# Earlier expert picks and a denser output projection in a two-layer diffusion step

**Trace summary.** How to read it: one execution, slowest core, us unless ns; L and a number is a source line. 1 busy time by engine, 2 the same in 40 slices (tenths; PEclk the granted TensorE clock), 3 DMA queues, 4 the chain that set the end, 5 groups by cost and what they waited for, 6 DMA issues and landing times.

```text
span 2594.0 us, 24123 instructions
## 1 busy us (share of the span) xinstructions
PE 2132.0 (82%) x7331; PEld 1115.6 (43%) x7331; DVE 1555.6 (60%) x3943; ACT 673.1 (26%) x1667; POOL 1694.0 (65%) x1565
## 2 busy tenths in 40 slices
PE   6958999977688777788977799998878888677776
PEld 4735655643344332343432465555443434222222
DVE  0155666677557875544565666667567799544444
ACT  1333254132212121314331323532212121211111
POOL 1036676556776667787767567675567777777774
PEclk9969999989899999999999899999989998999999
DMA  9979999999999999999999799999889999999997
GB/s 311 325 247 357 372 395 345 370 323 380 334 395 395 393 395 398 404 398 405 404 398 397 287 395 388 375 365 325 297 323 406 400 384 363 369 396 409 410 409 299
DMA packets 361139, 955.98 MB, mean 369 GB/s; under 512 B 29312, under 2 KB 160916, under 8 KB 360756
## 3 DMA queue, kind: packets, MB, share of 16 engines
q0 software_dynamic: 222048, 807.00, 80.9%
q1 hardware_dynamic: 101780, 103.58, 11.9%
q10 hardware_dynamic: 37184, 43.86, 4.9%
HBM read 951.97 MB, written 2.36 MB: 368 GB/s over the span
## 4 chain that ended last, share of the span: by engine, by line
PE 41%; DMA 20%; DVE 16%; POOL 14%; issue 6%; ACT 1%; ACTq 0%; SPq 0%; DVEq 0%; POOLq 0%
PE ps L1486 20%; DMA v_rows<-in_peer_v_dram,idx 14%; POOL u_rows L555 7%; PE ps L1241 6%; POOL v_rows L562 6%; DVE u_rows L1137 5%; DMA u_rows<-in_peer_u_dram,idx 4%; PE ps L1290 3%; PE ps L1437 3%; PE ps L1285 1%; DMA ring<-in_peer_v_dram,idx 1%; PE ps L1220 1%; PE ps L1409 1%; PE ps L1383 1%; DMA ring<-in_w_ada_dram 1%
## 5 line engine op out<-in xcount | busy, mean ns | idle before, releaser
L1486 PE MATMUL ps<-v_rows,diag 128*128 128x512 f32 x2772 | 1341.3, 617 | 358.4 <-DMA v_rows<-in_peer_v_dram,idx 279.9
L1137 DVE CUSTOM_DVE_ANT_0 u_rows<-u_rows,h 128x1024 f32<-128x1024 f32 x693 | 845.3, 1227 | 503.1 <-DMA u_rows<-in_peer_u_dram,idx 493.7
L555 POOL DMA_INDIRECT u_rows<-in_peer_u_dram,idx x693 | 761.7, 1099 | 439.6 <-DVE idx L931 208.0
L562 POOL DMA_INDIRECT v_rows<-in_peer_v_dram,idx x693 | 765.0, 1104 | 315.5 <-issue 166.8
L1486 PEld LDWEIGHTS ps<-v_rows,diag 128*128 128x128 f32 x2772 | 504.4, 194 | 1031.4 <-issue 883.0
L857 ACT ACTIVATE diag<-ident,weight 128x128 f32<-128x128 f32 x768 | 245.4, 390 | 410.5 <-DVE weight L1145 408.5
L851 ACT ACTIVATE gelu<-dots 128x4 f32<-128x4 f32 x192 | 39.4, 205 | 635.4 <-DVE dots L1137 626.5
L1486 PE MATMUL ps<-ring,diag 128*128 128x512 f32 x300 | 149.0, 629 | 38.8 <-DMA ring<-in_peer_v_dram,idx 30.1
L1241 PE MATMUL ps<-hT,q_tile 128*128 128x128 f32 (+1 forms) x1024 | 180.6, 330 | 0.0
L1241 PEld LDWEIGHTS ps<-hT,q_tile 128*128 128x128 f32 x1024 | 160.5, 194 | 34.8 <-issue 22.5
L1137 DVE CUSTOM_DVE_ANT_0 ring<-ring,h 128x1024 f32<-128x1024 f32 x75 | 91.8, 1228 | 64.4 <-DMA ring<-in_peer_u_dram,idx 63.5
(11 more groups left out here) (184 smaller groups left out, 1585.4 us busy)
## 6 DMA issues: line engine op xcount, KB each, us to landing
ring<-in_w_ada_dram SPq DMA_DIRECT2D x37, 1024.0 KB, 18.2
q_tile<-in_peer_wq_dram ACTq DMA_DIRECT2D x32, 1024.0 KB, 17.3
ring<-in_w_in_dram SPq DMA_DIRECT2D x23, 1024.0 KB, 18.7
ring<-in_w_out_dram SPq DMA_DIRECT2D x16, 1024.0 KB, 16.5
u_rows<-in_peer_u_dram,idx POOLq DMA_INDIRECT x693, 10.1
v_rows<-in_peer_v_dram,idx POOLq DMA_INDIRECT x693, 10.3
v_rows<-in_w_ada_dram SPq DMA_DIRECT2D x6, 1024.0 KB, 12.3
u_rows<-in_w_ada_dram SPq DMA_DIRECT2D x5, 1024.0 KB, 14.8
```

The source lines that it names most:

```text
L555: nc.gpsimd.indirect_dma_start(row(u_rows, n), None, table_u, bass.IndirectOffsetOnAxis(idx[:, turn % NB, k:k + 1], 0)).then_inc(u_landed[ ...
L562: nc.gpsimd.indirect_dma_start(row(v_rows, n), None, table_v, bass.IndirectOffsetOnAxis(idx[:, turn % NB, k:k + 1], 0)).then_inc(v_landed[ ...
L1137: V.tensor_tensor_reduce(out=row(u_rows, n), in0=row(u_rows, n), in1=h2[:, turn % NB, :], scale=1.0, scalar=0.0, op0=ALU.mult, op1=ALU.add ...
L1486: ins_ = M.matmul(ps_y[:, half * 512:(half + 1) * 512], diag[:, n % DIAGS, :], row(v_rows, n)[:, half * 512:(half + 1) * 512], start=(n % ...
```

**Old kernel.**

| what | value |
|---|---|
| busy: TensorE (PE), VectorE (DVE), ScalarE (ACT), GpSimd (POOL) | 2132.0, 1555.6, 673.1, 1694.0 us |
| DMA traffic, mean rate | 955.98 MB, 369 GB/s |
| of it the gathers (software queue) | 807.00 MB |
| u gathers (L555) idle until the indices came (idx, L931) | 208.0 us in 26 waits, the first 74.7 |
| the same, 160 to 260 us | 86.1 us in 2 waits |
| the same, 1900 to 1960 us | 14.8 us in 2 waits, the longer 14.2 |
| v gathers (L562) idle until TensorE freed a slot (L1486) | 148.1 us in 192 waits |
| output-projection weights, issue to landing, median | 16.5 us |

**Reference program.**

```python
def peer(h, wq, k1, k2, u, v):                # h: (T, 1024); u, v: 16384 experts x 1024
    q = (x @ wq).reshape(T, 8, 2, 128)        # 8 heads
    s1 = einsum('thd,nd->thn', q[:, :, 0], k1); s2 = einsum('thd,nd->thn', q[:, :, 1], k2)
    v1, i1 = top_k(s1, 16); v2, i2 = top_k(s2, 16)
    cand_s, cand_i = all 256 sums v1 + v2, and their i1 * 128 + i2
    top_s, pos = top_k(cand_s, 16); idx = cand_i[pos]; g = softmax(top_s)
    a = einsum('td,tkd->tk', x, u[idx])       # 8 heads x 16 picks = 128 rows of u a token
    return einsum('tk,tkd->td', g * gelu(a), v[idx])

def trunk_layer(x, ...):
    mix = concatenate([a_out, f_out, n_out, p_out]) @ w_out
    x = post_norm(ALPHA * x + g1 * mix); h2 = modulate(x, sh2, sc2)
    x = post_norm(ALPHA * x + g2 * peer(h2, ...))
```

**Modification.** Plans of latent stages (c = 1) get an output projection with one unit at every place where there was one at every second; what follows it in the stage (`post`, `query`) stands 8 places earlier. The late heads' starts move: from BASE + max(0, 16 h - 22) to BASE + 16 h - 32, bounded below by -9 in stage 0 and by eight places behind the start of the stage's `query` elsewhere. In stage 0 the starts of heads 1 to 7 go from 0, 10, 26, ..., 90 to -9, 0, 16, ..., 80; in stage 1 from 128, 138, 154, ... to 112, 128, 144, ...; in stage 2 from 384, 394, ... to 368, 384, ...; in stage 3 from 512, 522, ... to 496, 512, ....

```diff
@@ class Plan
-        self.post = self.out + self.pitch * OUT_T * self.nb
+        self.out_pitch = 1 if self.c else self.pitch
+        self.post = self.out + self.out_pitch * OUT_T * self.nb
         self.query = self.post + 3 * (self.nb - 1) + 6
@@ def late_at(s, h):
-    return BASE[s] + max(0, 16 * h - 22)
+    if s == 0:
+        return BASE[s] + max(-9, 16 * h - 32)
+    return max(PLANS[s].query + 8, BASE[s] + 16 * h - 32)
@@ def tile_at(tile):
-    return (p.proj + p.pitch * p.unit(j, 0) if kind == "in" else p.out + p.pitch * p.nb * j), 1
+    return (p.proj + p.pitch * p.unit(j, 0) if kind == "in" else p.out + p.out_pitch * p.nb * j), 1
@@ VectorE, mixer(s)
-                        yield T_.out + T_.pitch * v + 1
+                        yield T_.out + T_.out_pitch * v + 1
@@ TensorE, mixer(s)
-                        yield T_.out + T_.pitch * v
+                        yield T_.out + T_.out_pitch * v
```

**Outcome.** New time over old: 0.9853, so faster.

The kernel after took 2560.06 us in the median of four runs (2556.54 to 2566.88); beside it the kernel before took 2596.06 us. The ratio is 0.9853, with a 95% interval of 0.9825 to 0.9881: 1.5% faster, with the medians 36 us apart. The profiled execution took 2561.71 us, with a span of 2559.9 us.

The account below looks back on a forecast made before the run. The prediction took the gathers to bound the kernel, at 402 GB/s undisturbed. 63 us back from index waits, less 14 for the denser projection and 7 for TensorE's bound, made 42 us: 2552 us, range 2528 to 2578.

Parts of the forecast that it names:

- Which waits count: Gather queue: indices wanted about 13 places ahead of TensorE, second heads six places late; long waits make 78.5 us.
- What a wait is worth: Long index waits in the gather queue: taking 3 us off each for queue cover, about 63 us come back.
- the waits of 3 to 8 us of the other heads: Gather queue, waits besides the long ones: taken as covered by transfers already queued.
- The cost of the dense projection: Output projection of latent stages: 16 places go from 55 to 62 us, 7 us worse, twice.
- the wait of the last stage's head 0: Gather queue, start of the last stage: 13.1 us wait, about 10 us back.
- The other side: Output projection starved by three weight slots, index waits turned into TensorE or VectorE waits: near 2603 us; slower 0.06.
- The sum: Whole kernel: 63 - 14 - 7 = 42 us net gain.
- what meets TensorE's bound: First and fourth turns: some freed time meets TensorE's bound, 7 us off the gain.

**Why the prediction was right in sign and nearly right in size.**

The main cause: each of the four stages has a second head, the second group of 16 rows per token that its gathers fetch, and its indices were computed too late for the gathers that used them; now they are computed ahead. With the starts of the second heads alone moved and everything else as before, the kernel took 2558.92 us against 2592.15 us beside it, and its trace was 38.6 us shorter from the first place on. Of the 25 waits for indices (133.2 us) four went, and 61.9 us. What was left:

```profile
POOL u_rows L560 <- DVE idx L936: 71.3, 21, 13.1
```

With all heads earlier and the old output projection the kernel took 2543.89 us, by the trace 51.0 us less than before the change. The dense output projection took part of that back: with it the whole change took 2560.06 us, 16.2 us more by the trace. That loss hangs on the heads: with the second heads alone early the dense projection made the trace 1.2 us shorter, which is nothing, and with no head early 11.4 us longer.

**Which waits count: right.** The prediction said that the gather of a head wants its indices about 13 places ahead of TensorE, and that the second heads came six places late. It read the waits of 18.0, 21.8, 11.4 and 14.2 us as theirs and left open whether that of 13.1 us was a second head's or the last stage's first. The trace by place bears this out: the four waiting gathers are those of places 144, 400, 16 and 528, the first of a second head each, and the wait of 13.1 us is that of place 512, the last stage's head 0. When they began to wait, TensorE was 10 to 13 places behind them. In the kernel after none of them waits.

**What a wait is worth: too much, and not the same for each.** The prediction took 3 us off each wait for what the queue covers, so 65.4 - 12 = 53 us for the four second heads. They gave 38.6 us. By the stretches of the trace that hold them, the waits of 11.4, 18.0, 21.8 and 14.2 us gave back 6.6, 5.3, 14.8 and 14.4 us, and the rest of the trace got 2.5 us longer. The 3 us came from one stretch, which by its rate had lost 18.7 us around the wait of 21.8 us; the same sum for the other stretch, 60 x (1 - 281/402) = 18.1 us around a wait of 13.1 us, does not bear it out. The prediction also took the waits of 3 to 8 us of the other heads as covered. With the old projection the earlier starts of heads 2 to 7 gave another 12.4 us. That the two errors cancel is luck: 53 us forecast for the four waits, 51.0 us measured for all heads early.

**The cost of the dense projection: near in size, wrong in its parts.** The prediction gave 55 us to the 16 places beside a latent stage's projection before, and 62 us after: eight places with a unit each in 41 us, and the eight behind them at 2.6 us each. From TensorE's start on the expert rows of one place to that of another, with all heads early, stage 1 shows this:

```
us on TensorE           80 to 88   88 to 96   96 to 128
old projection            31.6       27.5       105.1
dense projection          45.4       33.3        93.2
```

The eight places with units cost what was forecast, 13.8 us more. The eight behind them were to take 21 us and took 33.3. The rows of these two stretches in the kernel after have GB/s in the last column and VectorE's busy time as the third of the five:

```profile
452.30:497.70 45.40, 45.40 (x198) 34.44 (x197) 19.22 (x52) 4.42 (x11) 20.54 (x22) 1.00 0.87 300
497.70:531.00 33.30, 19.48 (x58) 9.54 (x56) 30.64 (x65) 13.18 (x28) 17.22 (x15) 0.88 0.67 222
```

and with the old projection and all heads early:

```profile
455.70:487.30 31.60, 31.60 (x134) 22.27 (x133) 14.64 (x42) 3.34 (x11) 21.69 (x21) 1.00 0.98 354
487.30:514.80 27.50, 27.50 (x97) 18.23 (x96) 19.26 (x48) 7.03 (x14) 16.13 (x16) 1.00 0.98 365
```

Behind the units TensorE was busy for 19.5 of the 33.3 us and VectorE for 30.6: the steps that follow the projection (`post`) stand there now, 8 places earlier, and memory fell to 222 GB/s, lower than beside the units. Of the 19.6 us lost by place 96, 11.9 came back by place 128. So the cost that stayed in stage 1, 8.5 us with the projection dense in that stage alone, is near the 7 us forecast, but not by the forecast's path.

Against these 7 us a stage the prediction's sum holds about 10 us for the wait of the last stage's head 0, which only the dense projection removes, as it lets that head be picked 8 places earlier. That credit failed. With the projection dense in the last stage alone the wait was gone, and the trace was 5.9 us longer all the same: the gathers stood for row slots in the 48 places ahead instead, which got 14.8 us longer where the 16 places of the wait got 10.9 us shorter. With both stages dense the cost was 16.2 us, where the prediction's terms make 14 - 10 = 4.

How the slots fill shows in stage 1, where no index wait remains to blur it. This is the chain of work that ended last in the kernel after (start us, us):

```profile
461.13 3.45 PE ps L1440 x16
464.59 1.72 PE ps L1489 x4
466.30 3.45 PE ps L1440 x16
469.76 1.78 PE ps L1244 x16
471.54 1.72 PE ps L1489 x4
```

A projection unit follows every place, so a place takes 5.17 us where the gathers alone need 2.6, and parts of a late head's query (L1244) fall in between: the first stage's last head starts at place 80 now, with the units, where it started at 90. The row slots fill up, and the gathers stop. From place 80 to 96, counted by VectorE's dot products, which run six places ahead of TensorE, GpSimd waited for slots

```profile
POOL v_rows L565 <- PE ps L1489: 20.6, 8, 4.7
POOL u_rows L558 <- DVE dots L1140: 8.3, 5, 2.8
```

in the kernel after, and with the old projection and all heads early

```profile
POOL v_rows L565 <- PE ps L1489: 5.5, 5, 2.7
POOL u_rows L558 <- DVE dots L1140: 5.4, 4, 2.6
```

Memory's rate over places 80 to 96, 96 to 112 and 112 to 128, counted the same way, is in the last column for the kernel after:

```profile
437.60:508.10 70.50, 64.68 (x247) 42.60 (x245) 39.58 (x100) 14.00 (x33) 35.12 (x32) 0.98 0.84 288
508.10:567.40 59.30, 45.00 (x152) 25.59 (x152) 41.54 (x111) 20.08 (x47) 35.51 (x32) 0.91 0.91 334
567.40:611.30 43.90, 37.46 (x101) 19.28 (x102) 30.59 (x91) 9.30 (x24) 33.70 (x31) 0.92 1.03 401
```

And of the kernel with the old projection and all heads early:

```profile
442.80:496.20 53.40, 50.97 (x196) 32.57 (x195) 33.08 (x87) 11.03 (x30) 36.23 (x32) 1.00 0.98 357
496.20:542.50 46.30, 36.99 (x125) 22.00 (x124) 37.05 (x72) 18.50 (x39) 29.18 (x27) 0.96 0.91 324
542.50:608.10 65.60, 56.87 (x184) 33.37 (x183) 38.85 (x138) 15.02 (x36) 38.17 (x37) 0.92 1.03 388
```

With a unit at every second place TensorE needs 3.45 + 3.43 = 6.9 us for two places and memory fell no lower than 324 GB/s. With a unit at every place it fell to 288, and the 48 places took 173.7 us instead of 165.3. Little of that can be made up: where nothing else interferes memory moves 401 GB/s in the kernel after and 402 in the kernel before, and in the 43.9 us behind the slow places it is at 401 already. The Trainium skill (Trainium Kernel Development and Optimization, Key Constraints) says that transfers issued from the different queues run on the same 16 DMA engines. The rates here agree: from 1089 to 1289 us, with eight weight tiles beside them, the gathers moved 70.85 MB, or 354 GB/s of the 401; alone, from 2250 to 2400 us, they moved 409.

No run separates the packed units from what moved with them (`post`, `query`, and in the last stage the second head's start), so which of these costs the time is argued from the rows above and not shown.

**The other side: half seen.** The prediction feared that the three weight slots would starve the dense projection while the index waits only turned into others, which would make the kernel slower. The profile's page of the kernel after shows 0.5 us of idle time before the units, for no weights:

```profile
L1440 PE MATMUL ps<-ring,hT 128*128 128x256 f32 x384 | 86.4, 379 | 0.5 <-issue 0.5
```

But 103 of the 133 us of index waits did turn into waits for slots.

**The sum.** Forecast: 53 + 10 for the waits, less 14 for the projection and 7 for what meets TensorE's bound, 42 us. Measured by the trace: 51.0 for the heads less 16.2 for the projection, 34.8 us. The 7 for TensorE's bound was worked out from no row, and no run measures it by itself; that the total came near owes something to it and to the errors that cancel.

Left open: by which path heads 2 to 7 give their 12.4 us with the old projection, and 5 us the other way with the dense one. 11.9 of these 17.4 us stand between places 80 and 160, beside stage 1's projection, where the first stage's last head now falls among the units. No run moved that head alone, so its meeting with the units is a likely reason and not a shown one.

**What to carry to other kernels.**

Where gathers bound a kernel, find the place at which each index list is wanted, run-ahead counted in, and put its computation ahead of that; a long wait is worth at most about its length, and often less (here 39 us came back of 65, and of single waits between a third and all). Before packing TensorE's other work more densely to have a result sooner, price the places beside it and those behind it: here the buffers filled, memory idled, and the wait removed was paid for ahead of it. Try two such changes apart as well as together: here the one cost nothing or 16 us, as the other stood.

**What the runs showed of the hardware that was not expected.**

The first place came after 166.4 to 182.0 us in kernels whose steps ahead of it hardly differ, and the granted clock goes with it. Stretches of five us of the kernel after, with the granted clock in the third column from the end and the memory's rate in the last:

```profile
85.00:90.00 5.00, 4.32 (x52) 2.84 (x50) 0.00 (x0) 2.58 (x6) 2.06 (x4) 1.00 1.10 364
90.00:95.00 5.00, 4.36 (x39) 3.00 (x35) 1.03 (x4) 3.31 (x9) 0.00 (x0) 1.00 1.07 371
95.00:100.00 5.00, 5.00 (x49) 2.90 (x48) 1.86 (x8) 2.37 (x11) 0.00 (x0) 1.00 1.10 350
115.00:120.00 5.00, 5.00 (x24) 4.39 (x24) 0.85 (x2) 0.00 (x0) 0.00 (x0) 1.00 0.90 318
```

and of the kernel with the dense projection in stage 3 alone:

```profile
85.00:90.00 5.00, 3.65 (x35) 2.52 (x33) 0.29 (x1) 2.48 (x8) 0.00 (x0) 1.00 1.07 377
90.00:95.00 5.00, 2.65 (x19) 1.24 (x19) 0.45 (x2) 1.67 (x4) 0.00 (x0) 0.62 1.10 365
95.00:100.00 5.00, 5.00 (x29) 3.06 (x28) 1.03 (x4) 1.28 (x5) 0.00 (x0) 0.50 1.10 348
115.00:120.00 5.00, 5.00 (x19) 3.91 (x19) 1.40 (x6) 1.60 (x7) 0.00 (x0) 0.50 0.04 14
```

In the second, TensorE was busy for 3.65 us from 85 to 90 us and for 2.65 us from 90 to 95 us; in the latter stretch the clock fell to 0.50 (1.2 GHz), and it stayed so until after 125 us although the engine was then busy for 4.8 to 5.0 us of every five: 29 matmuls between 95 and 100 us instead of 49. Its first place came 14.9 us later, which is why its median tells less than its trace. The eight traces fall in line: where the clock stood at 1.00 from 60 to 130 us the first place came after 166.4 and 167.1 us; where its means over five us make 10 to 14 us at 0.50 in that time, after 170.0 to 172.4 us; where they make 38 us, after 181.1 and 182.0 us. No run held the clock alone, so this is a close match and not an experiment.

The Trainium skill (TensorE: Matmul & The Clock Gate, Part 1) says that the throttled clock is the default and that activity releases it. The fall behind the idle time here agrees; the stay at 0.50 while the trace counts the engine as busy does not, nor does a fall to 0.71 and then 0.50 between 105 and 115 us in the kernel with the second heads early and the projection dense, where TensorE had been busy for all of the ten us before. In this kernel a difference of less than half a per cent should be read from the first place on.
